# Ada transfers issued by GpSimd in a queue of their own, and the first columns turned at once

**Trace summary.** The page is one execution under the profiler, slowest core; times in us unless marked ns, Lnnn a source line. Parts: engine busy times, 40 slices in busy tenths (PEclk is TensorE's granted clock), DMA queues, the critical chain, the costliest instruction groups (busy, mean ns, idle before and its releaser), DMA issues.

```text
span 2570.1 us, 29977 instructions
## 1 busy us (share of the span) xinstructions
PE 2355.6 (92%) x10746; PEld 1858.3 (72%) x10746; DVE 884.0 (34%) x1171; ACT 1006.3 (39%) x1205; POOL 1688.0 (66%) x706
## 2 busy tenths in 40 slices
PE   4789978988999999999989767999999999999987
PEld 1457754676888888888867646878888888888765
DVE  2244556555112212112164998041111111111244
ACT  2123354443434444444434222444444444444433
POOL 0000000019888888888869766998888888888886
PEclk8889998999999999999999879999999999999998
DMA  9899964365666666666636423565655655565543
GB/s 379 289 330 312 323 247 157 115 221 197 208 208 205 204 206 208 206 204 206 208 125 212 149 88 108 176 197 185 192 188 190 192 189 189 191 191 188 171 149 130
DMA packets 238310, 516.06 MB, mean 201 GB/s; under 512 B 15149, under 2 KB 20994, under 8 KB 233506
## 3 DMA queue, kind: packets, MB, share of 16 engines
q1 hardware_dynamic: 235840, 512.55, 59.6%
q10 hardware_dynamic: 2402, 2.60, 0.6%
HBM read 510.90 MB, written 4.19 MB: 200 GB/s over the span
## 4 chain that ended last, share of the span: by engine, by line
PE 78%; DVE 8%; DMA 5%; POOL 3%; issue 3%; ACT 1%; DVEq 0%; SPq 0%; ACTq 0%
PE ps L1773 72%; DMA ada_raw<-in_w_ada 4%; POOL w_lo L847 3%; PE ps L1792 2%; DVE conv L931 1%; PE ps L1686 1%; POOL fm_lo L864 1%; DMA bias<-rel_dram 1%; PE ps L1738 0%; DVE rstd L1180 0%; DVE y L1146 0%; PE ps L1957 0%; PE ps L1934 0%; DVE conv L1012 0%; PE ps L1933 0%
## 5 line engine op out<-in xcount | busy, mean ns | idle before, releaser
L847 POOL TENSOR_TENSOR w_lo<-raw,w_hi 128x1024 fp32r<-128x1024 f32 x660 | 1636.4, 2485 | 829.7 <-ACT w_hi L576 828.8
L576 ACT ACTIVATE w_hi<-raw 128x1024 fp32r<-128x1024 f32 x766 | 809.2, 1058 | 1355.1 <-PE ps L1773 1292.9
L1773 PE MATMUL ps<-w_hi,fm_hi 128*128 128x512 f32 (+1 forms) x2176 | 857.6, 394 | 57.1 <-POOL w_lo L847 34.1
L1773 PE MATMUL ps<-w_hi,fm_lo 128*128 128x512 f32 (+1 forms) x2176 | 848.7, 390 | 0.0
L1773 PE MATMUL ps<-w_lo,fm_hi 128*128 128x512 f32 (+1 forms) x2176 | 848.6, 390 | 0.0
L1773 PEld LDWEIGHTS ps<-w_hi,fm_hi 128*128 128x128 f32 x2176 | 411.5, 189 | 171.3 <-issue 36.7
L1773 PEld LDWEIGHTS ps<-w_lo,fm_hi 128*128 128x128 f32 x2176 | 411.2, 189 | 85.5
L1773 PEld LDWEIGHTS ps<-w_hi,fm_lo 128*128 128x128 f32 x2176 | 411.7, 189 | 82.3
L1773 PE MATMUL ps<-w_hi,hid_hi 128*128 128x512 f32 x704 | 277.1, 394 | 2.5 <-issue 2.5
L1773 PE MATMUL ps<-w_lo,hid_hi 128*128 128x512 f32 x704 | 274.8, 390 | 0.0
L1773 PE MATMUL ps<-w_hi,hid_lo 128*128 128x512 f32 x704 | 274.7, 390 | 0.0
(11 more groups left out here) (277 smaller groups left out, 1416.5 us busy)
## 6 DMA issues: line engine op xcount, KB each, us to landing
raw<-in_w_gate SPq DMA_DIRECT2D x176, 512.0 KB, 3.5
raw<-in_w_up SPq DMA_DIRECT2D x176, 512.0 KB, 3.5
raw<-in_w_down SPq DMA_DIRECT2D x176, 512.0 KB, 3.5
ada_raw<-in_w_ada SPq DMA_DIRECT2D x80, 1024.0 KB, 8.8
raw<-in_w_in SPq DMA_DIRECT2D x120, 512.0 KB, 3.7
raw<-in_w_out SPq DMA_DIRECT2D x64, 512.0 KB, 3.5
ada_wide<-in_w_ada SPq DMA_DIRECT2D x16, 1024.0 KB, 5.5
raw<-in_w_ple_gate SPq DMA_DIRECT2D x32, 512.0 KB, 3.5
```

The source lines that it names most:

```text
L576: act.activation(w_hi[:, hi_slot, :, 0:width], raw[:, slot, :, 0:width], ACT.Copy).then_inc(hi_ready, 1)
L847: pool.tensor_tensor(w_lo[:, slot, :, 0:width], raw[:, slot, :, 0:width], w_hi[:, hi_slot, :, 0:width], ALU.subtract).then_inc(lo_ready, 1)
L1773: last = pe.matmul(banks[t][:, 0:width], a, b, start=kt == 0 and k == 0, stop=kt == kts - 1 and k == 2)
```

**Old kernel.**

| what | value |
|---|---|
| median of three runs | 2573.85 us (2572.27 to 2574.17) |
| the profiled execution's own time | 2571.91 us |
| its span in the trace | 2570.1 us |
| TensorE matmul busy | 2355.6 us (92%) |
| VectorE / ScalarE / GpSimd busy | 884.0 / 1006.3 / 1688.0 us |
| bytes moved, mean rate | 516.06 MB, 201 GB/s |
| ada pieces in the chain that ended last | 4% of the span |

**Task.**

```
    c_act = jax.nn.silu(c)
    mod = c_act @ w_ada[l] + b_ada[l]
    sh1, sc1, gt1, sh2, sc2, gt2 = [m[:, None, :] for m in jnp.split(mod, 6, axis=-1)]
    h = rms_norm(x, g_norm1[l]) * (1 + sc1) + sh1
    proj = h @ w_in[l]
    ...
    x = x + gt1 * mix
    h2 = rms_norm(x, g_norm2[l]) * (1 + sc2) + sh2
    ...
    x = x + gt2 * ffn
```

**Modification.** GpSimd issues the 80 ada transfers, one after another, right after it has set up its constants; SyncE's list keeps the weights and the bias reads, in their former order. In TensorE's order the first `turn_columns` stands directly behind group 0; the two ada pieces that stood ahead of it follow it, and the pieces between the products of the first three units shift by one.

```diff
@@ SyncE @@
-            def ada(n):
-                if n >= ADA:
-                    sp.wait_ge(ada_used, n - ADA + 1)
-                first, end, half = ADA_GROUPS[n // KT]
-                src = ...
-                sp.dma_start(ada_raw[:, n % ADA, :].rearrange("p (v n) -> p v n", v=2), src).then_inc(ada_landed[n % ADA], 16)
             sp.dma_start(x[:, :, :], ...).then_inc(x_landed, 16)
-            for n in range(10):
-                ada(n)
-            for n in range(RAW):
-                ada(10 + n)
-                weights(n)
-            for n in range(16, 22):
-                ada(n)
-            for i in range(12):
-                weights(i + RAW)
-                ada(22 + i)
-            for n in range(34, 38):
-                ada(n)
-            for i in range(12, FIRST["out1"]):
-                weights(i + RAW)
-                if i < FIRST["q_b"] and i % 4 == 3:
-                    ada(38 + (i - 15) // 2)
-                    ada(39 + (i - 15) // 2)
-                if i in (FIRST["q_b"] + 1, FIRST["q_b"] + 5):
-                    ada(64 + (i - FIRST["q_b"] - 1) // 2)
-                    ada(65 + (i - FIRST["q_b"] - 1) // 2)
+            for p in range(FIRST["out1"] + RAW):
+                weights(p)
             sp.wait_ge(rel_stored, 16)
             bias_load(0)
             bias_load(1)
-            for h in range(2 * HEADS - ADA):
-                if 2 <= h < HEADS:
-                    sp.wait_ge(bias_used, h - 1)
-                    bias_load(h)
-                ada(64 + ADA + h)
+            for h in range(2, HEADS):
+                sp.wait_ge(bias_used, h - 1)
+                bias_load(h)
@@ GpSimd @@
+            def ada(n):
+                if n >= ADA:
+                    pool.wait_ge(ada_used, n - ADA + 1)
+                first, end, half = ADA_GROUPS[n // KT]
+                src = ...
+                pool.dma_start(ada_raw[:, n % ADA, :].rearrange("p (v n) -> p v n", v=2), src).then_inc(ada_landed[n % ADA], 16)
             pool.affine_select(out=ident[:, :], ...)
+            for n in range(ADA_PIECES):
+                ada(n)
             rests(LO_DVE, FIRST["ffn1"] + AHEAD)
@@ TensorE @@
+            turn_columns(0)
             ada(KT)
-            ada(KT + 1)
-            turn_columns(0)
             for p in range(4 * IN1_HALVES):
                 ...
                 in1(p)
-                ada(KT + 2 + p)
-            ada(2 * KT - 2)
-            ada(2 * KT - 1)
+                ada(KT + 1 + p)
+            for n in range(KT + 1 + 4 * IN1_HALVES, 2 * KT):
+                ada(n)
             turn_columns(1)
```

More of the change, by code:

```diff
@@ L406, in down @@
             sp.dma_start(raw[:, slot, :, :], view[:, k, n * NW:(n + 1) * NW]).then_inc(raw_landed[slot], 16)
-        ada_part = io["w_ada"].rearrange("(k p) (v h n) -> p k v h n", p=P, v=6, h=2)
         @block.sync
@@ L417, in piece @@
                 sp.dma_start(raw[:, slot, :, 0:width], view[:, k0:k0 + PK, cols]).then_inc(raw_landed[slot], 16)
-            def ada(n):
-                if n >= ADA:
-                    sp.wait_ge(ada_used, n - ADA + 1)
-                first, end, half = ADA_GROUPS[n // KT]
-                src = ada_part[:, n % KT, first, :, :] if half is None else ada_part[:, n % KT, first:end, half, :]
-                sp.dma_start(ada_raw[:, n % ADA, :].rearrange("p (v n) -> p v n", v=2), src).then_inc(ada_landed[n % ADA], 16)
             def weights(p):
@@ L876, in operand_while @@
                         rests(p + 4 * unit_pieces + AHEAD, p + 4 * unit_pieces + AHEAD + LATE)
+            ada_part = io["w_ada"].rearrange("(k p) (v h n) -> p k v h n", p=P, v=6, h=2)
+            def ada(n):
+                if n >= ADA:
+                    pool.wait_ge(ada_used, n - ADA + 1)
+                first, end, half = ADA_GROUPS[n // KT]
+                src = ada_part[:, n % KT, first, :, :] if half is None else ada_part[:, n % KT, first:end, half, :]
+                pool.dma_start(ada_raw[:, n % ADA, :].rearrange("p (v n) -> p v n", v=2), src).then_inc(ada_landed[n % ADA], 16)
             pool.memset(ident[:, :], 0.0).then_inc(pool_step, 1)
```

**Estimate beforehand.** Ahead of the first input products TensorE was taken to be bound by bytes, with TensorE busy from 185 us on. The terms 13 + 3 + 3 = 19 us gave 2555 us, between 2538 and 2574.

**Effect.** New time over old: 0.9979, so close to no change.

The changed kernel takes 2567.26 us (median of 20 runs, 2564.43 to 2572.69) beside 2572.89 us for the kernel before on the same chip. The ratio is 0.9979 with a 95% interval of 0.9972 to 0.9986: faster by about 5.4 us (3.6 to 7.2), where 19 us were forecast. The span went from 2570.1 to 2565.6 us.

A forecast was written before the change was run, and what follows sets the result against it.

The forecast's parts named there:

- the earlier first turn: Ahead of the first input products: without two ada pieces before it, the turn can start about 13.4 us earlier.
- a weight piece: A wait of 7.44 us at 165 us, caused by the one list, counted as 3 us of gain.
- a bias read: In the attention, a wait of 4.57 us for a read issued behind an ada transfer; counted as 3 us.
- about 13 of 17.5 us of transfer: From 60 to 100 us: one list leaves 17.5 us of full transfer unused; about 13 us would be kept.
- The forecast way to be slower: GpSimd's transfers start later, queues disturb each other: 160 us of transfer-bound work lose 16 us, 2590 us; slower had chance 0.10.

**Why the prediction was wrong.**

The direction held: the kernel is faster, by 5.4 us. The forecast of 19 us was the sum of 13 us from the earlier first turn (the `turn_columns` behind the first group of ada pieces) and the bytes that then flow, 3 us from a weight piece and 3 us from a bias read that stood behind others in SyncE's list. That the direction held is in part luck: the earlier turn by itself brought nothing that can be measured.

The earlier turn came as said, 13 us sooner (75.98 to 62.99 us). **The step that failed is the next one: that about 13 of 17.5 us of transfer were left unused by the one list and would be kept.** The 17.5 us were the difference between 401 GB/s and the 272 and 180 GB/s from 60 to 100 us. But the DMA engines were 0.88 and 0.72 busy in those windows, so by that share some 8 of the 40 us were unused. The row showed both numbers, and only the GB/s were read. The slow transfers were the work of a store: ScalarE writes the 2 MB bias table in that very stretch, with at most 8 packets in flight, at 49 GB/s, and the pieces beside it slow down. With the store cut to 16 KB, and the bias reads taking their rows from what is left of it, the kernel before took 2554.8 us instead of 2572.7, 18 us less; from 80 to 100 us it moved 362 GB/s, and an ada piece issued from 60 to 110 us took 8.4 us to land instead of 17.5 (medians). The change doesn't touch the store.

The main cause of the small gain is that the first turn wasn't what the end waited for. TensorE needs the ada pieces of the second group before the second turn, and running the first turn earlier hardly makes them arrive sooner: with the new order of TensorE alone, and SyncE issuing everything, the first turn came 13.2 us earlier, the second 2.0 us, and the kernel took 2572.12 us, a ratio of 1.0 (0.999 to 1.0009). The windows from 0 to the second turn show what it waits for; the kernel before, the changed kernel, the new order alone, and the changed kernel with 8.4 MB less in the second group (the last two columns are the busy share of the DMA engines and GB/s):

```profile
0.00:143.49 143.49, 86.93 (x442) 37.98 (x443) 32.81 (x65) 28.87 (x36) 0.89 (x8) 0.83 0.95 340
...
0.00:138.86 138.86, 90.52 (x443) 40.39 (x443) 32.80 (x65) 28.53 (x36) 26.42 (x44) 0.89 0.97 351
...
0.00:141.49 141.49, 93.80 (x443) 39.62 (x443) 32.80 (x65) 28.86 (x36) 0.89 (x8) 0.83 0.96 343
...
0.00:125.79 125.79, 86.26 (x442) 39.47 (x442) 32.80 (x65) 28.53 (x36) 23.49 (x44) 0.91 0.90 306
```

Time by rate gives 48.8 MB before, 48.7 MB after and 48.5 MB with the new order alone, with the DMA engines 0.95 to 0.97 busy: the second turn stands where the same bytes have arrived, and in the changed kernel it stands 4.6 us earlier because they came at 351 instead of 340 GB/s. That the bytes set its place is read from these windows and only in part shown by a run. With 8.4 MB less the second turn did come at 125.8 instead of 138.9 us, and the kernel took 2562.07 us, 5 us less than the changed one; but the rate fell to 306 GB/s, so bytes alone don't set it while the store runs. With the store cut as well, the new order gave 2556.5 us beside 2554.8 us with the old one, so the earlier turn shows no gain there either; in the changed kernel with the store cut, 46.2 MB came at 380 GB/s, close to the 401 of the best windows.

The measured gain comes with the queue. With GpSimd issuing the ada pieces and TensorE's old order the kernel took 2567.94 us, a ratio of 0.9984 (0.9975 to 0.9994), beside 0.9979 (0.9972 to 0.9986) for the whole change. There the second of the two pieces ahead of the first turn was multiplied at 66.94 instead of 74.12 us, but the second turn came only 1.4 us earlier (142.07 against 143.49 us), so the sooner pieces explain little of the 4.8 us. Why they land sooner is open: the store was issued at 57.15 us there and at 54.06 us before, so they may just have met less of it, or the pieces may get a larger share beside it from a queue of their own; that was not taken apart. The store isn't the whole reason for the gain, since with the store cut the changed kernel still took 2550.5 us beside 2554.8 us for the kernel before. The mean granted clock of an execution also differs, in the medians 0.967 to 0.968 with the queue and 0.961 to 0.964 with one list, in either order of TensorE; whether that is a cause or a result of fewer waits stays open.

The weight piece was forecast to bring 3 us and brought none: the wait of 7.44 us at 165.67 us is one of 8.68 us at 157.80 us. Behind it the clock took back some of the lead that the changed kernel had over the kernel before: a group of 12 matmuls took 5.46 us after, at a granted clock of 0.50 (the lower level, 1.2 GHz), and 3.00 us before, at 1.00 (2.4 GHz); just ahead of it TensorE had stood idle for 3.84 us after and for 2.60 us before, waiting for VectorE's low part. That lead went from 6.6 to 4.1 us. The change isn't the reason, as the same group took 5.46 us with the new order alone and 5.44 us in the kernel before with the store cut, both with SyncE issuing everything.

The bias read was forecast to bring 3 us. The wait for it, 4.57 us at 368.76 us, is no longer in the chain of work that ended last, and over the attention the changed kernel's lead grew from 3.7 to 5.7 us, about 2 us; the later stages gave back 1.2 us, and 4.5 us were left at the end. The lead of 5.7 us is read at the norm ahead of the feed-forward, first before, then after:

```profile
568.79 0.61 ACT L806 ACTIVATE y<-x 128x512 f32<-128x512 f32 x1
...
563.06 0.61 ACT L776 ACTIVATE y<-x 128x512 f32<-128x512 f32 x1
```

With the queue alone the lead grew from 1.0 to 1.9 us over the same stage. So this term was right in kind and too large, in single profiles.

The forecast way to be slower, that two queues cost a tenth of the rate, did not come. The queue alone made the kernel faster. From 40 to 50 us, with no store in flight, the ada pieces from GpSimd's queue moved 4.08 MB, and SyncE's queue 4.02 MB in the same 10 us before; with the store cut and both queues in flight the changed kernel moved 390 and 401 GB/s from 80 to 120 us.

**What to carry to other kernels.**

Where a stage waits for transfers, ask how many bytes must have arrived at its end and at what rate they come; reordering the consumers hardly changed either here (48.8 to 48.5 MB, 340 to 343 GB/s), and the wait turned up again at the next piece. Read GB/s only beside the busy share of the DMA engines: here a low rate with busy engines meant expensive packets (180 GB/s at a share of 0.72), and the list of queues for that window named whose. A store from few partitions is worth looking for first: cutting this one was worth three times the change studied here (18 against 5.4 us). Whether the same 2 MB written from more rows would cost less was not run.

**What the runs showed of the hardware that was not expected.**

A 2 MB store from 8 partitions kept at most 8 packets in flight, ran at 47 to 49 GB/s for 43 to 45 us, and slowed the pieces beside it: 1 MB pieces issued from 60 to 110 us took 17.5 us to land in the kernel before and 8.4 us with the store cut (medians), and one of 0.5 MB beside the store took 19.53 us with the engines 74% busy. Loads of 1 MB issued by GpSimd lost no rate against SyncE's queue (4.08 and 4.02 MB in 10 us), and each kept GpSimd for 0.68 us on average, 54.3 us for the 80, in a stretch in which it had nothing else to do:

```profile
L855 POOL DMA_DIRECT2D ada_raw<-in_w_ada x80 | 54.3, 680 | 386.1 <-PE ps L1773 384.1
```
